# Residual squares ahead of modulation row copies and turns, and more branch squares added on VectorE

### Which function is being tuned?

```python
def rmsnorm(x, g):
    return x * lax.rsqrt(jnp.mean(x * x, axis=-1, keepdims=True) + EPS) * g

def modulate(x, shift, scale):
    return x * (1 + scale) + shift

for i in range(2):
    sh1, sc1, gt1, sh2, sc2, gt2 = split(silu(c) @ w_mod[i] + b_mod[i], 6)
    y = token_mixing(modulate(rmsnorm(x, g_mix_pre[i]), sh1, sc1) @ w_in[i]) @ w_out[i]
    x = x + gt1 * rmsnorm(y, g_mix_post[i])
    ffn = swiglu if i == 0 else moe_swiglu
    x = x + gt2 * rmsnorm(ffn(modulate(rmsnorm(x, g_ffn_pre[i]), sh2, sc2)), g_ffn_post[i])
```

### What does the change do?

Layer 0's near end: only chunk (1, 1) is copied ahead of the residual's squares; the copy of (1, 2) stands behind them, that of (1, 3) behind the modulation, with the turns moved likewise. Far end: VectorE adds seven of the branch's eight squares (four before), ScalarE scales two of the last four tiles ahead of Ln, and the chunks (1, 4), (1, 5) and (1, 6) are copied one by one, with the residual's squares in front of the last two copies. Bank numbers in the plan follow (not shown).

```diff
@@ TensorE
-                    square_sum(("ssq", 2 * L), KD, TOK)
-                    mods("entry1")
+                    square_sum(("ssq", 2), KD, TOK)
+                    mod_cols(1, 5)
+                    mod_rows(1, 6)
...
+                if L:
+                    mod_cols(1, 6)
                 acc = begin(("a", L))
...
                 last_square(("yss", 2 * L), n)
-                mods("residual" if L == 0 else "last")
-                square_sum(("ssq", 2 * L + 1), KD, n)
-                if L == 0:
-                    mods("entry")
+                if L:
+                    mods("last")
+                    square_sum(("ssq", 3), KD, n)
+                else:
+                    mod_rows(1, 1)
+                    mod_rows(1, 2)
+                    mod_cols(1, 1)
+                    square_sum(("ssq", 1), KD, n)
+                    mod_cols(1, 2)
+                    mod_rows(1, 3)
                     first = range(3)
...
                         row_products(KD + k, tiles, x_high[:, k, :], x_low[:, k, :], k == 0, k == KD - 1)
+                    mod_cols(1, 3)
...
-                    added_squares(("yss", 1), 4, TOK)
-                    mods("second")
+                    last_square(("yss", 1), TOK)
+                    mod_rows(1, 4)
+                    mod_rows(1, 5)
+                    mod_cols(1, 4)
@@ ScalarE
                         square(xT[:, k, :], TOK)
+                    take_rows((1, 5))
                     inverse_rms(("ssq", 2 * L), TOK, D)
-                    take_rows(*MODS["entry1"])
                 modulate(2 * L, L, 0, 0, in_high)
+                if L:
+                    take_rows((1, 6))
...
-                take_rows(*MODS["residual" if L == 0 else "last"])
+                take_rows(*(MODS["last"] if L else ((1, 1),)))
                 for k in range(KD):
                     act.wait_ge(res_ready, 2 * L * KD + k + 1)
                     square(xT[:, k, c0:], n)
+                if L == 0:
+                    take_rows((1, 2))
                 inverse_rms(("ssq", 2 * L + 1), n, D)
+                modulate(2 * L + 1, L, 3, c0, x_high if L == 0 else None)
                 if L == 0:
-                    take_rows(*MODS["entry"])
-                modulate(2 * L + 1, L, 3, c0, x_high if L == 0 else None)
+                    take_rows((1, 3))
...
+                    for m in (4, 5):
+                        gated(("y2", m), m, 0, 5, 0)
                     inverse_rms(("yss", 1), n, D)
-                    for m in range(4, KD):
+                    take_rows((1, 4))
+                    for m in (6, 7):
                         gated(("y2", m), m, 0, 5, 0)
-                    take_rows(*MODS["second"])
@@ VectorE
-                    take_mods(*MODS["entry1"])
+                    take_mods((1, 5), (1, 6))
...
-                take_mods(*MODS["residual" if L == 0 else "last"])
+                take_mods(*(MODS["last"] if L else ((1, 1),)))
...
-                    take_mods(*MODS["entry"])
+                    take_mods((1, 2))
...
+                        if j == 2:
+                            take_mods((1, 3))
...
-                    split_in(("qk", 1, 0), ("qk", 1, 1), ("qk", 1, 2))
+                    split_in(("qk", 1, 0), ("qk", 1, 1))
+                    for k in range(4, KD - 1):
+                        add_one_square(("yss", 1), k, TOK)
+                    split_in(("qk", 1, 2))
                     add_branch(1, lambda k: ("y2", k), 0)
-                    take_mods(*MODS["second"])
+                    take_mods((1, 4))
```

More of the change, by code:

```diff
@@ L59 @@
 MODS = {"start": ((0, 0), (0, 1), (0, 2), (0, 3)), "keys": ((0, 4), (0, 5)), "added": ((0, 6), (0, 7)),
-        "states": ((0, 8), (0, 9)), "outputs": ((0, 10), (0, 11), (1, 0)), "residual": ((1, 1), (1, 2)),
-        "entry": ((1, 3),), "second": ((1, 4), (1, 5)), "entry1": ((1, 6),), "keys1": ((1, 7), (1, 8)),
+        "states": ((0, 8), (0, 9)), "outputs": ((0, 10), (0, 11), (1, 0)), "keys1": ((1, 7), (1, 8)),
         "states1": ((1, 9),), "last": ((1, 10), (1, 11))}
@@ L257, in plan @@
             use(("ssq", 2 * L), 4)
-            mods("entry1", (6, 7))
+            use(("mcol", 1, 5), 5)
+            use(("mrow", 1, 6), 6, ("mod", 1, 6))
         for m in range(RT):
@@ L262, in plan @@
             use(("k", L, m), rot(), ("qk", L))
+        if L:
+            use(("mcol", 1, 6), 7)
         use(("a", L), rot(), ("a", L))
@@ L303, in plan @@
         use(("yss", 2 * L), 4)
-        if L == 0:
-            mods("residual", (6, 7, 0, 1, 2, 3))
-        else:
[L307 to L310, removed]
+        if L:
+            mods("last", (6, 7))
+            use(("ssq", 3), 5)
+        else:
+            use(("mrow", 1, 1), 6, ("mod", 1, 1))
+            use(("mrow", 1, 2), 7, ("mod", 1, 2))
+            use(("mcol", 1, 1), 0)
+            use(("ssq", 1), 5)
+            use(("mcol", 1, 2), 1)
+            use(("mrow", 1, 3), 6, ("mod", 1, 3))
             for j in range(JF):
                 use(("ffg", j), rot(), ("ff", j // 2))
+                if j == 1:
+                    use(("mcol", 1, 3), 7)
                 use(("ffu", j), rot(), ("ff", j // 2))
@@ L317, in plan @@
             use(("yss", 1), 4)
-            mods("second", (5, 6, 7))
+            use(("mrow", 1, 4), 5, ("mod", 1, 4))
+            use(("mrow", 1, 5), 6, ("mod", 1, 5))
+            use(("mcol", 1, 4), 7)
     for i in range(2):
@@ L348, in hybrid_backbone @@
     chunk_order.remove(("qk", 1))
-    chunk_order.insert(chunk_order.index(("mod", *MODS["second"][0])), ("qk", 1))
-    chunk_order.insert(chunk_order.index(("mod", *MODS["residual"][0])), ("ff", 0))
+    chunk_order.insert(chunk_order.index(("mod", 1, 4)), ("qk", 1))
+    chunk_order.insert(chunk_order.index(("mod", 1, 1)), ("ff", 0))
     for half in range(2):
@@ L889, in last_square @@
                 end(pe.matmul(acc[:, 0:n], ones[:], sq[:, (nsq[0] - 1) % 2, 0:n], start=False, stop=True))
[L891 to L899, removed]
             def square_sum(name, tiles, n):
```

### What did one profiled run look like?

The page is one execution under the profiler, slowest core; times in us unless marked ns, Lnnn a source line. Parts: engine busy times, 40 slices in busy tenths (PEclk is TensorE's granted clock), DMA queues, the critical chain, the costliest instruction groups (busy, mean ns, idle before and its releaser), DMA issues.

```text
span 1722.6 us, 21510 instructions
## 1 busy us (share of the span) xinstructions
PE 1630.1 (95%) x8580; PEld 1119.1 (65%) x8580; DVE 940.2 (55%) x1318; ACT 528.6 (31%) x667; POOL 4.0 (0%) x13
## 2 busy tenths in 40 slices
PE   6999999999999999998999999999999999988886
PEld 4688675888888885797878833788348873422222
DVE  6688765544446775699589810898118971100002
ACT  5421334200000005414577601675017740000001
POOL 0000000000000000000000000000000000000000
PEclk9999999999999999999999999999999999999999
DMA  9420976233321326328689999999999999999996
GB/s 337 164 98 1 343 253 227 70 94 95 95 97 37 134 83 213 106 91 294 270 296 370 400 366 420 419 419 421 385 419 420 420 421 416 421 419 420 420 418 267
DMA packets 132571, 476.26 MB, mean 276 GB/s; under 512 B 10626, under 2 KB 41828, under 8 KB 101732
## 3 DMA queue, kind: packets, MB, share of 16 engines
q1 hardware_dynamic: 130640, 474.25, 70.8%
q10 hardware_dynamic: 1812, 0.41, 0.1%
HBM read 473.58 MB, written 1.05 MB: 276 GB/s over the span
## 4 chain that ended last, share of the span: by engine, by line
PE 75%; SPq 9%; DVE 6%; DMA 3%; ACT 3%; issue 3%; ACTq 0%; DVEq 0%; POOL 0%; POOLq 0%
PE ps L949 10%; PE ps L951 10%; PE ps L950 10%; PE ps L1304 8%; PE ps L1419 7%; SPq L816 7%; PE ps L1411 6%; PE ps L1413 6%; PE ps L1354 3%; SPq L820 3%; PE ps L913 2%; PE ps L872 2%; DMA ring<-in_e_w 2%; DMA work<-in_e_w 2%; PE ps L1280 1%
## 5 line engine op out<-in xcount | busy, mean ns | idle before, releaser
L1304 PE MATMUL ps<-ring,work 128*64 128x512 f32 (+1 forms) x1088 | 218.5, 544 | 19.8 <-DMA ring<-in_e_w 17.0
L949 PE MATMUL ps<-ring_rounded 128*128 128x512 f32 (+1 forms) x536 | 190.5, 355 | 2.9 <-DVE norms L2431 1.6
L1304 PEld LDWEIGHTS ps<-ring,work 128*64 128x64 f32 x1088 | 74.4, 136 | 161.0 <-issue 111.5
L2061 DVE TENSOR_TENSOR ring_rounded<-ring,hT_rounded 128x2048 fp32r<-128x2048 f32 (+1 forms) x80 | 165.4, 2086 | 21.1 <-ACT hT_rounded L1943 20.5
L2650 DVE TENSOR_TENSOR norms<-work,ps 128x512 f32<-128x512 f32 (+1 forms) x20 | 11.5, 617 | 282.8 <-PE ps L1304 282.8
L951 PE MATMUL ps<-ring_rounded 128*128 128x512 f32 (+1 forms) x472 | 163.3, 346 | 0.0
L1943 ACT CAST hT_rounded<-ring 128x2048 fp32r<-128x2048 f32 (+1 forms) x80 | 139.5, 1755 | 35.2 <-PE ps L1413 27.8
L951 PE MATMUL ps<-mixT_rounded,ring_rounded 128*128 128x512 f32 x328 | 127.6, 389 | 0.0
L1354 PE MATMUL ps<-ring,mixT 128*64 128x512 f32 x480 | 110.7, 598 | 11.1 <-DMA ring<-in_e_w 11.1
L949 PE MATMUL ps<-mixT_rounded,work_rounded 128*128 128x512 f32 x304 | 118.3, 389 | 0.0
L950 PE MATMUL ps<-hT_rounded,work_rounded 128*128 128x512 f32 x304 | 118.3, 389 | 0.0
(11 more groups left out here) (318 smaller groups left out, 2797.9 us busy)
## 6 DMA issues: line engine op xcount, KB each, us to landing
ring<-in_e_w SPq DMA_DIRECT2D x204, 1024.0 KB, 17.9
ring<-in_e_w SPq DMA_DIRECT2D x112, 768.0 KB, 13.3
ring<-in_w_mod SPq DMA_DIRECT2D x20, 2048.0 KB, 9.7
ring<-in_w_in SPq DMA_DIRECT2D x11, 2048.0 KB, 8.0
ring<-in_w SPq DMA_DIRECT2D x22, 1024.0 KB, 7.9
mixT<-in_e_w SPq DMA_DIRECT2D x18, 1024.0 KB, 20.4
work<-in_e_w SPq DMA_DIRECT2D x18, 1024.0 KB, 20.8
ring<-in_w_mod SPq DMA_DIRECT2D x8, 1024.0 KB, 11.7
```

What stands on the lines that cost most here:

```text
L949: pe.matmul(acc, w_high_, x_high_, start=first, stop=False)
L1304: ins = pe.matmul(narrow_bank(w, b)[H * side:H * side + H, 0:n], xsel[:, k, 0:H], words[:, o:o + n], start=(k == 0), stop=(k == KD - 1), s ...
L2061: return dve.tensor_tensor(dst, src, high, ALU.subtract)
```

### How long did it take before?

| | |
|---|---|
| median of 3 runs | 1728.6 us (1723.86 to 1729.2) |
| the profiled execution | 1724.4 us, span 1722.6 us |
| TensorE matmul busy | 1630.1 us (95%) |
| VectorE, ScalarE busy | 940.2 us (55%), 528.6 us (31%) |
| chain that ended last, by engine | PE 75%; SPq 9%; DVE 6%; DMA 3%; ACT 3%; issue 3% |
| DMA | mean 276 GB/s over the span |

### What did the forecast say?

A serial chain of squares, sums, Ln, Exp, scaling, adds and modulation was taken to set the time at the dense layer's ends; 5.1 us (far) and 0.5 (near), 5.6 off 1728.6, gave 1722.9 us, range 1717.5 to 1727.5.

### What happened to the run time?

New time over old: 1.0059, so slower.

The change made the kernel slower. Its median is 1735.9 us (1730.47 to 1738.84, 7 runs), that of the kernel before on the same chips 1725.48 us (1719.09 to 1729.64, 7 runs); the ratio is 1.0059, 95% interval 1.0041 to 1.0077. The profiled execution took 1736.1 us, its span is 1734.2 us.

The account below looks back on a forecast made before the run.

Parts of the forecast that it names:

- That the near end would gain 0.5 us: Near end: last square 0.2 us earlier, copy ahead of the modulation 0.3 us; moved turns hidden; net 0.5 us.
- That a copy ahead of the modulation and the earlier last square would save 0.5 us there: Near end: the last add's square, starting at 290.54, gives 0.2 us, the copy ahead of the modulation 0.3 us.
- That the turns behind the first three units would be hidden: Near end: turns moved behind the first three units should fall in TensorE's wait for VectorE's next split.
- That the far end would gain 5.1 us: Far end: 5.5 us by the second Ln, 0.25 from a copy, against 0.63 for turns; net 5.1 us.
- From the branch's first square of the last four to Ln: Far end: VectorE adding squares 4 to 6 brings Ln from 661.36 to about 659.0, 2.4 us.
- From Ln to Ln: Far end: residual squares keep up with the adds; second Ln moves from 677.45 to near 672.0, 5.5 us in all.
- the saved copy: Far end, after the second Ln: a copy out of the way of the modulation gives 0.25 us more.
- the turns that follow the q and k products: Far end: one group of turns, hidden before, now follows the q and k products and costs 0.63 us.
- That what is saved upstream arrives at the end: Both ends: the chain of waits runs through them, work behind only follows, so savings should reach the kernel's end.
- The strongest way to end slower: Modulation weights arrive too late, TensorE stands behind them and holds up the residual's sum; about 1734 us, slower 0.06.

### Why was the prediction wrong?

The forecast was 1722.9 us, from 5.6 us off 1728.6 (5.1 at the far end, 0.5 at the near end; the subtraction gives 1723.0); measured were 1735.9 against 1725.48 us, some 10 us slower. The main cause of the slowdown is a bank of PSUM, the memory that takes TensorE's sums, held too long. The change moved VectorE's read of turned chunk (1, 2) behind the norm ahead of the dense mixer, while the chunk stayed in bank 1, where the mixer's first sum goes. TensorE stood idle for 16.63 us and then worked at half clock for some microseconds. With another bank for that chunk, and nothing else altered, the kernel went from 1735.9 to 1717.96 us; with the late read alone added to the kernel before, it went from 1726.01 to 1742.41 us. The near end lost 17 us and the far end's change gained 6.7, which gives the 10.

**That the near end would gain 0.5 us.** This is the step that failed, by sign and by size: it was a loss of about 17 us. A wait for the bank had no term in the forecast, which took it as nothing without a reason. The forecast followed ScalarE's copies, the adds and TensorE's turns, and looked for free time around each moved instruction. It did not ask, for each PSUM bank written, who reads it last, where that read stands in its engine's program, and who needs the bank next. VectorE's read stands in the diff as a moved call, and the forecast's text does not speak of it. It costs 0.18 us; its place decided 16 us. Two bank numbers in the plan and the position of one call showed it without a run.

From the landmark (the first row product of chunk (1, 1)) to the mixer's fourth unit the loss was 16.9 us (before 313.91 less 279.09, after 333.43 less 281.69). It is made of 15.3 us of later start, and the eight steps of the first three units and the turns then took 19.5 us (313.92 to 333.43), against 17.9 us (296.04 to 313.91, the last 0.96 of it waiting for VectorE to split weights into high and low parts). The half clock lies in those 19.5 us: a product of these units took 0.63 us at first, and 0.39 once the clock was back.

**That a copy ahead of the modulation and the earlier last square would save 0.5 us there.** With another bank for the chunk the first product of the mixer came 16.74 us after the landmark, against 16.95 before, so 0.2 us was saved. Ln did not move (13.35 us after the landmark before, 13.34 with the other bank); only the copy behind it was saved.

**That the turns behind the first three units would be hidden.** Right: with the other bank they run at 314.60, and TensorE still waits 0.51 us for VectorE's split after them, where it waited 0.96 us before.

**That the far end would gain 5.1 us.** The mechanism held, and the sum was a little too high: 4.05 us in the traces, in three terms. From the branch's first square of the last four to Ln the gain is 1.44 us (6.49 to 5.05), where 2.4 were forecast. The forecast had Ln 1.4 us behind the end of the last square (657.6 to 659.0); it came 2.2 us behind it (677.26 to 679.50). The sum is made by two matmuls, one over what VectorE has added up and one over the last square. The first waits for VectorE's last add, the second stands behind it (677.50 and 678.44), and Ln comes 2.0 us after the first has begun. This time from the last square to Ln is the term that was mis-sized. From Ln to Ln it is 2.85 us (16.09 to 13.24; forecast 3.1). Behind that, 0.24 us is lost (21.41 to 21.65 from the second Ln to the decay product; forecast 0.4), the saved copy less the turns that follow the q and k products.

In the kernel before, part of the far end's time belonged to a lower granted clock (the last three figures are the clock, the DMA share and GB/s):

```profile
665.00:670.00 5.00, 2.93 (x11) 1.77 (x12) 5.00 (x10) 2.74 (x6) 0.00 (x0) 0.86 0.79 253
670.00:675.00 5.00, 5.00 (x10) 1.63 (x9) 3.33 (x11) 2.78 (x5) 0.00 (x0) 0.80 0.46 172
```

TensorE was busy 2.93 of 5 us in the first of these. In the kernel with only the late read added, which has the same instructions here, it was busy 2.83 of 5 us, the clock was at 1.00, and the stretch from the branch's squares to the decay product took 42.49 us, not 43.99. So of the 4.05 us some 1.5 may be the clock's, and 2.5 the order's; in one trace each this is an estimate.

**That what is saved upstream arrives at the end.** It did, and with more. The kernel with the changed far end alone gained 4.0 us up to the decay product and 6.7 us in the time. The surplus is told below; nothing in the forecast foresaw it. The near end's loss arrived in full: from the landmark to the end of the span it is 1452.5 us in the kernel after and 1435.6 with another bank for the chunk, 16.9 us less.

**The strongest way to end slower**, modulation weights that come too late, did not happen; from 676 to 716 us the wait list of the kernel after has TensorE waiting for ScalarE and VectorE alone, at most 1.2 us in all for one line, and for no load. The way that did happen was not on the list.

### What carries over to other kernels?

When a read of PSUM moves in one engine's program, follow its bank and not only its duration: the next writer of that bank waits for the read, and in the plan that writer may belong to another stage. One guard is to give a value that is read late a bank that no near tile needs; reading it early did as well here (1717.96 and 1718.20 us). The Trainium skill, "PSUM — Partial Sum Buffer", section "PSUM bank collisions raise a hardware error", asks for semaphores by bank; this kernel has them, and the trace agrees with what they do, 16.63 us of waiting for a reduce of 0.18 us.

### What did the runs show that was not expected?

Behind the decay product the kernel after took 3.93 us less than the kernel before, with no changed instruction there. It shows first between the first and the second expert, where TensorE branches to the code for another width. The first row is of the kernel before, from its timeline:

```profile
1078.28 3.64 PE L1280 MATMUL ps<-work 64*128 64x512 f32 x8 [4.61 <-issue]
```

The kernel with the late read alone has the same, from its timeline:

```profile
1094.50 3.40 PE L1280 MATMUL ps<-work 64*128 64x512 f32 x8 [4.94 <-issue]
```

and the kernel after:

```profile
1090.23 1.99 PE L1290 MATMUL ps<-work 64*128 64x512 f32 x8 [1.74 <-issue]
```

"issue" means that nothing in the profile's semaphores released it. The two kernels with the old far end idle 4.6 and 4.9 us there, and their eight matmuls take 3.64 and 3.40 us, at a granted clock of 0.50 to 0.66; the four with the new far end idle 1.5 to 1.8 us, and their eight take 1.99, in the kernel after at 1.00. In two of those four the profile puts the end of the idle time down to a copy of ScalarE's.

What ended the idle time shows in the DMA records. The profile has queues of a kind that it calls "instruction". On one of them, q8, a packet of 16 KB lands shortly before TensorE goes on:

| kernel, us | last matmul ahead of the branch ends | packet starts | lands | next matmul |
|---|---|---|---|---|
| before | 1073.67 | 1075.72 | 1076.81 | 1078.28 |
| late read alone | 1089.56 | 1091.93 | 1093.02 | 1094.50 |
| after | 1088.49 | 1087.67 | 1088.76 | 1090.23 |

From landing to the next matmul it is 1.47 or 1.48 us in these three, and 1.45 to 1.48 in the other three; that this queue feeds TensorE is read from this timing alone. With the old far end the packet starts over 2 us after the last matmul, with the new one 0.8 to 1.0 us ahead of its end. The Trainium skill, "Runtime: NRT & Kernel Launch", section "Instruction fetch mechanics", states that a taken branch outside the fetched window stalls until its page is loaded; the trace agrees: in the kernel before the 4.61 us of idle time end 1.47 us after the packet has landed. Why the packet comes earlier with the new far end is not shown. TensorE's program is shorter by six matmuls ahead of the branch there (8574 against 8580), so its branch targets lie elsewhere; that this is the reason is only argued.

The idle time reaches the end by way of the loads of the experts' weights. These are windows of the kernel before and of the kernel after, each from 500 to 525 us behind the decay product:

```profile
1198.79:1223.79 25.00, 25.00 (x116) 12.35 (x116) 7.38 (x11) 1.17 (x2) 0.00 (x0) 1.00 0.97 369
```

```profile
1214.32:1239.32 25.00, 25.00 (x116) 9.80 (x116) 3.73 (x6) 1.67 (x3) 0.00 (x0) 1.00 1.02 418
```

The kernel before moves 369 GB/s and not 418 there, 1.2 MB less, which is 2.9 us at 420 GB/s. Up to there the two had moved as much, 163.8 MB each since the decay product. From there to near the end both load at about 420 GB/s and the lag stays. TensorE works without a pause in both windows, but in the kernel before it is 5.3 us further behind by then, and the loads wait for buffers that it frees. So about 2.9 of the 3.93 us enter here, and they explain most of what the far end's change returned (6.7 us) beyond its own stretch (4.0 us). No run changed the branch alone, so this path is read from the traces and not shown by an experiment.
